# The Mamba mixer's gate tiles projected one pair earlier, with dt turned and summed inside the B and C units and the out projection begun in the last pair

### Which function is being tuned?

```python
def mamba2_mixer(h, ...):
    proj = h @ w_in                                   # z (2048), x (2048), B and C (4 groups x 128 each), dt (32)
    xc = silu(conv_b + sum(xin[:, k:k + L] * conv_w[k] for k in range(4)))
    dt = softplus(dt_raw + dt_bias); a = -exp(a_log)
    y, h_fin = ssd_scan(xs, dt, a, bm, cm, ssm0)      # chunks of 128: cumsum(dt*a), C.B^T, decay, states
    y = (y + d_skip[:, None] * xs) * silu(z)          # the gate
    y = y * rsqrt(mean(y * y over the 512 of a group) + eps) * gate_norm
    return y @ w_out, h_fin, conv_new
```

### What was edited?

The work is the same; its order and its place in PSUM change.

- **dt.** `turn_dt` moves from behind x0 to the middle of unit 6 of `b_and_c`, `b_c_product(0)` into the middle of unit 7, `cumulate` ahead of x0, and the products of groups 1 to 3 into x0, into z0 and behind z0. DVE's `keep_dt` and `mask_cb(0)` stand ahead of its waits for units 6 and 7; ACT's `keep_b` and `keep_cumulated` and the first exponentials are spread likewise. All groups now share banks 5 to 7, with bank 4 for dt.
- **Gates.** z0 is projected ahead of the pairs; in pair p PE projects x and z of pair p + 1. DVE evicts z of pair p + 1 and applies its gate (`gate`) before `gated(p)`.
- **Out.** Eight y tiles (`EARLY`) are split in pairs 12 to 15: `low_part` stands behind the gate. In the last pair PE does six of them for the first out tile where z stood, then the rest with `out_products`; `Y_ORDER` permutes `w_out`'s K tiles.

```diff
+EARLY = (0, 1, 2, 4, 5, 6, 9, 10)
+Y_ORDER = EARLY + tuple(t for t in range(NX) if t not in EARLY)
+SCALED = (0, 1, 2, 3, 4, 5, 6, 7, 9, 10, 8, 11)
...
                 for c in range(2 * GROUPS):                              # PE, b_and_c
                     pe.wait_ge(evicted, TILE["bc"] + c + 1)
-                    unit(PLAN["bc"] + c, 0, NK, (c + 1) % 2, tiles_of(xhi), tiles_of(xlo), 0, True, True)
+                    half_unit(PLAN["bc"] + c, 0, (c + 1) % 2, 0)
+                    if c == 6:
+                        turn_dt()
+                    if c == 7:
+                        b_c_product(0)
+                    half_unit(PLAN["bc"] + c, 0, (c + 1) % 2, 1)
...
             def turn_dt():
                 pe.wait_ge(dt_dve, 7)
...
                     turn_x(p, first)                                     # PE, body
-                    if more and not first:
-                        half_unit(n + 1, 2 * p, 0, 1)
-                    if not more:
-                        pe.wait_ge(evicted, m + 2 * p + 3)
-                        half_unit(n + 1, 2 * p, 0, 0)
+                    if more:
+                        half_unit(n + 2, 2 * p, 0, 1)
+                    else:
+                        pe.wait_ge(evicted, TILE["out"] + 2)
+                        out_products(0, 0, 4)
                     states(p, g)
...
+                cumulate()
                 pe.wait_ge(evicted, m)
                 half_unit(n, 0, 1, 0)
+                b_c_product(1)
                 half_unit(n, 0, 1, 1)
-                turn_dt()
-                b_c_products()
+                pe.wait_ge(evicted, m + 1)
+                half_unit(n + 1, 0, 0, 0)
+                b_c_product(2)
+                half_unit(n + 1, 0, 0, 1)
+                b_c_product(3)
...
+            def out_products(d, first, end):
+                n = PLAN["out"] + 2 * (first // NK) + d
+                pe.wait_ge(weights_lo, n + 1)
+                for i in range(first, end):
+                    pe.wait_ge(y_lo, i + 1)
...
             def mixer_out():                                             # PE
-                pe.wait_ge(evicted, TILE["out"] + 2)
-                residual("out", [NK, NK], tiles_of(yhi), tiles_of(ylo), y_lo, 0, kwise=True)
+                out_products(0, 6, 8)
+                pe.wait_ge(y_step, 5 * NX - 2)
+                pe.wait_ge(ss_final, NX)
+                out_products(1, 0, 4)
+                group_sum(GROUPS - 1, 6)
+                out_products(1, 4, 8)
+                out_products(0, 8, 12)
...
                     if more:                                             # ACT, body
-                        if not first:
-                            act.wait_ge(z_ready, p)
+                        act.wait_ge(z_ready, p + 1)
                         conv_act(p + 1 + 2 * GROUPS)
-                    split_hi(n + 4 if more else n + 3, 2 * p)
...
+                        split_hi(n + 5, 2 * p)
+                        if p >= 12:
+                            high_part(p - 12)
+                        if p == 14:
+                            high_part(3)
+                        gate(p + 1)
...
                         conv_out(xs, j + 2 * GROUPS)                     # DVE, body
-                    dve.wait_ge(units_done, n + 2 * p + (3 if more else 2))
-                    if p >= 3:
-                        dve.wait_ge(gsum_step, p - 2)
-                    dve.scalar_tensor_tensor(halves(yall[:, p, :]), out_of(0), 0.5, halves(rstd[:]), ALU.mult,
-                                             ALU.mult).then_inc(evicted, 1)
+                        evict_z(j)
+                        gate(j)
+                        if p >= 12:
+                            low_part(p - 12)
+                        if p == 14:
+                            low_part(3)
                     gated(p)
                     if more:
-                        weighted(p + 1, False)
-                        split_lo(n + 4, 2 * p)
+                        weighted(j, False)
+                        if p == 14:
+                            low_part(4)
+                            low_part(5)
+                        split_lo(n + 5, 2 * p)
...
-                    pool.wait_ge(evicted, m + 2 * p + (5 if more else 4))    # POOL, body
+                    if more:
+                        pool.wait_ge(evicted, m + 2 * p + 6)
                     if p:
                         add_square(p - 1)
...
-finish=range(p - 5, p - 4) if 5 <= p < 15 else range(10, 12) if p == 15 else ()
+finish=SCALED[p - 5:p - 4] if 5 <= p < 14 else SCALED[9:11] if p == 14 else SCALED[11:] if p == 15 else ()
```

More of the change, by code:

```diff
@@ L704, in turn_x @@
                 pe.wait_ge(conv_done, 2 * (2 * GROUPS + p) + 2)
-                if not first:
+                if first:
+                    pe.wait_ge(b_kept, 2 * GROUPS)
+                    pe.wait_ge(cb_kept, 2 * GROUPS)
+                else:
                     pe.wait_ge(hT_ready, p)
-                if not first:
                     pe.wait_ge(y_step, 5 * p - 2)
@@ L802, in heads @@
+                half_unit(n + 1, 0, 0, 1)
+                b_c_product(3)
                 for p in range(NX):
                     body(p, p // 4, first=p == 0, more=p < NX - 1, stats=p // 4 - 1 if p in (5, 9, 13) else None)
+            def out_products(d, first, end):
[3 more added lines that the diff above has]
+                    pe.wait_ge(y_lo, i + 1)
+                    t, cols = Y_ORDER[i], slice(i % NK * P, (i % NK + 1) * P)
+                    for a, (wt, y) in enumerate(((whi, yhi), (whi, ylo), (wlo, yhi))):
+                        for half in range(2):
+                            last = pe.matmul(acc[:, 2 * d + half, 0:HALF], wt[n % 2][:, cols],
+                                             y[:, t, half * HALF:(half + 1) * HALF],
+                                             start=i == 0 and a == 0, stop=i == NX - 1 and a == 2)
+                if end % NK == 0:
+                    last.then_inc(units_done, 1)
@@ L1138, in b_and_c @@
                     conv_act(c, acc_c)
+                    if c == 6:
+                        keep_b(0)
                     if c in (0, 3):
@@ L1224, in body, with gate @@
                     if more:
-                        if not first:
-                            act.wait_ge(z_ready, p)
+                        act.wait_ge(z_ready, p + 1)
                         conv_act(p + 1 + 2 * GROUPS)
-                    split_hi(n + 4 if more else n + 3, 2 * p)
-                    act.wait_ge(evicted, TILE["xz"] + 2 * p + (5 if more else 4))
-                    act.wait_ge(conv_done, 2 * ((p + 1 if more else p) + 2 * GROUPS) + 2)
-                    act.activation(th[:, 0:T], yall[:, p, :], ACT.Tanh).then_inc(z_tanh, 1)
-                    if more:
+                        split_hi(n + 5, 2 * p)
[4 more added lines that the diff above has]
+                        gate(p + 1)
                         square(p)
                         skip(p + 1)
+                        if p == 14:
+                            high_part(4)
+                            high_part(5)
                     if stats is not None:
                         group_rstd(stats, 3)
+                def gate(p):
+                    act.wait_ge(evicted, TILE["xz"] + 2 * p + 4)
+                    act.wait_ge(conv_done, 2 * (p + 2 * GROUPS) + 2)
+                    act.activation(th[:, 0:T], yall[:, p, :], ACT.Tanh).then_inc(z_tanh, 1)
                 def skip(p):
@@ L1242, in skip @@
                     act.activation(yd[:], xs[:], ACT.Copy, scale=column(G_D, p)).then_inc(skip_ready, 1)
+                keep_b(1)
                 split_hi(n + 2, 0)
-                keep_b()
+                keep_b(2)
+                exponentials(0)
                 conv_act(2 * GROUPS)
-                exponentials(0)
+                keep_b(3)
+                split_hi(n + 3, 0)
+                gate(0)
                 skip(0)
@@ L2104, in heads @@
                         sequence_b(p // 4)
-                    body(p, p // 4, first=p == 0, more=p < NX - 1, finish=range(p - 5, p - 4) if 5 <= p < 15 else range(10, 12) if p == 15 else ())
+                    body(p, p // 4, first=p == 0, more=p < NX - 1, finish=SCALED[p - 5:p - 4] if 5 <= p < 14 else SCALED[9:11] if p == 14 else SCALED[11:] if p == 15 else ())
                 add_square(NX - 1)
@@ L2207 @@
     ux, uz = units(wx), units(wz)
-    w_out = units(I["ssm_w_out"][0])
+    w_out = units(I["ssm_w_out"][0].reshape(NX, P, D_MODEL)[list(Y_ORDER)].reshape(D_INNER, D_MODEL))
     w_out[1:3] = w_out[2:0:-1].copy()
```

213 lines of the change are left out of this document (112 added, 101 removed).

### What does the profiler show before the change?

How to read it: one execution, slowest core, us unless ns; L and a number is a source line. 1 busy time by engine, 2 the same in 40 slices (tenths; PEclk the granted TensorE clock), 3 DMA queues, 4 the chain that set the end, 5 groups by cost and what they waited for, 6 DMA issues and landing times.

```text
span 2371.4 us, 45875 instructions
## 1 busy us (share of the span) xinstructions
PE 2289.3 (97%) x17251; PEld 2226.9 (94%) x17251; DVE 1674.5 (71%) x2615; ACT 1039.2 (44%) x1804; POOL 354.9 (15%) x312
## 2 busy tenths in 40 slices
PE   8999999989999899999999999999998899999997
PEld 8999999988888799999999999999997799999997
DVE  7999933668889844999952489996246459999622
ACT  5444522445666633444432344444236424444412
POOL 0000011214455422000012100000123240000011
PEclk9999999999999999999999999999999899999998
DMA  3222222335455422222222312222231012222222
GB/s 135 89 88 89 88 91 89 128 101 163 158 168 170 135 89 98 80 88 88 89 90 88 105 64 99 88 89 88 89 122 40 24 60 90 99 88 88 88 90 75
DMA packets 63653, 230.57 MB, mean 97 GB/s; under 512 B 7392, under 2 KB 7520, under 8 KB 63392
## 3 DMA queue, kind: packets, MB, share of 16 engines
q1 hardware_dynamic: 52560, 187.72, 23.0%
q0 software_dynamic: 10704, 41.10, 5.6%
q10 hardware_dynamic: 288, 0.37, 0.0%
HBM read 216.57 MB, written 14.56 MB: 97 GB/s over the span
## 4 chain that ended last, share of the span: by engine, by line
PE 79%; DVE 8%; issue 6%; ACT 4%; POOL 1%; DMA 1%; DVEq 0%; POOLq 0%; ACTq 0%; SPq 0%
PE psum L494 36%; PE psum L568 30%; PE psum L531 8%; ACT hhi L1010 1%; PE psum L728 1%; POOL probs L2135 1%; PE psum L723 1%; DVE part L1483 1%; DVE hloB L1478 1%; DVE cacc L1662 1%; DVE opraw_own L1445 1%; PE psum L922 1%; ACT th L1122 1%; DVE wlo L1413 1%; DVE wlo L1455 0%
## 5 line engine op out<-in xcount | busy, mean ns | idle before, releaser
L1413 DVE TENSOR_TENSOR wlo<-wraw,whi 128x1024 fp32r<-128x1024 f32 x197 | 270.0, 1371 | 323.1 <-ACT whi L974 318.6
L974 ACT ACTIVATE whi<-wraw 128x1024 fp32r<-128x1024 f32 x189 | 199.9, 1057 | 584.1 <-PE psum L494 557.5
L568 PE MATMUL psum<-Blo,whi 128*128 128x288 f32 x1216 | 363.0, 299 | 0.0
L568 PE MATMUL psum<-Bhi,wlo 128*128 128x288 f32 x1216 | 360.8, 297 | 0.0
L568 PE MATMUL psum<-Bhi,whi 128*128 128x288 f32 x1216 | 359.1, 295 | 0.0
L494 PE MATMUL psum<-hhi,whi 128*128 128x288 f32 x1408 | 304.0, 297 | 1.5 <-issue 1.3
L494 PE MATMUL psum<-hhi,wlo 128*128 128x288 f32 x1408 | 302.8, 296 | 0.0
L568 PE MATMUL psum<-Bhi,ophi_own 128*128 128x288 f32 x912 | 271.5, 298 | 13.4 <-DVE part L1483 7.7
L568 PE MATMUL psum<-Blo,ophi_own 128*128 128x288 f32 x912 | 269.2, 295 | 0.0
L568 PE MATMUL psum<-Bhi,oplo_own 128*128 128x288 f32 x912 | 268.5, 294 | 0.0
L568 PEld LDWEIGHTS psum<-Bhi,whi 128*128 128x128 f32 x1216 | 229.8, 189 | 0.0
(11 more groups left out here) (312 smaller groups left out, 5085.6 us busy)
## 6 DMA issues: line engine op xcount, KB each, us to landing
wraw<-w SPq DMA_DIRECT2D x349, 512.0 KB, 3.4
A<-cum_rows POOLq DMA_DIRECT2D x16, 576.0 KB, 4.0
h0s<-ssm_state POOLq DMA_DIRECT2D x16, 512.0 KB, 4.9
h0T<-ssm_state_t POOLq DMA_DIRECT2D x16, 512.0 KB, 5.2
ssm_s<-h0s POOLq DMA_DIRECT2D x16, 512.0 KB, 3.8
x<-x_in SPq DMA_DIRECT2D x8, 288.0 KB, 7.2
y<-ybuf SPq DMA_DIRECT2D x8, 288.0 KB, 2.7
kv_kept<-cache_kv POOLq DMA_DIRECT2D x1, 1920.0 KB, 8.9
```

The source lines that it names most:

```text
L568: last = pe.matmul(of_p[p], wt[:, cols], m[:, p, k, :], start=k == 0 and i == 0, stop=k == NK // 2 - 1 and i == 2)
L974: act.activation(whi[n % 2][:], wraw[RAW[n]][:], ACT.Copy).then_inc(weights_hi, 1)
L1413: dve.tensor_tensor(wlo[n % 2][:], wraw[RAW[n]][:], whi[n % 2][:].bitcast(F32), ALU.subtract).then_inc(weights_lo, 1)
```

### How fast was the old version?

| | |
|---|---|
| median of three runs | 2373.55 us |
| the profiled execution | 2373.24 us, its span 2371.4 us |
| PE busy | 2289.3 us, 97% of the span, 17251 matmuls |
| DVE / ACT / POOL busy | 71% / 44% / 15% |
| mean granted clock of TensorE | 0.984 |

### What was predicted before the run?

PE, busy for 97% of the span, was taken to bound the kernel. Entry −3.8, pairs +15.7 and tail +5.3 sum to +17.2 on the profiled 2373.24 us: 2390.4, forecast 2390, range 2373 to 2398.

### What happened to the run time?

Run time went up by 0.64%.

The changed kernel took 2387.64 us (median of four runs, 2385.7 to 2395.2), the kernel before 2372.78 us beside it (four runs): a ratio of 1.0064, 95% interval 1.0045 to 1.0083. Measured again with five runs it took 2390.17 us, ratio 1.0070 (1.0056 to 1.0084). It is slower by 15 to 17 us; the forecast was 2390, with 2373 to 2398 as its range.

A forecast was written before the change was run, and what follows sets the result against it.

The forecast's parts named there:

- the pairs: Pairs 1 to 13: the gate ahead of the PSUM reads delays `yo`, so `turn_x` waits; +15.7 us.
- the tail: Pairs 14, 15 and the first two out tiles: added 16.85, gone 11.55, so +5.3 us.
- Entry: Units 6, 7, x0, z0 and pair 0: old waits and halved clock go, dt's wait comes; −3.8 us.
- from pair 5 on I let the gate wait for both: Gate held until both GpSimd multiplications end, `yo` 4.95 after the eviction: a new 1.6 us wait in each such pair.
- rival A: GpSimd lets the gate in after the square alone: pairs +2.2, tail +2.4, total 2374.0 us; chance 0.16.
- Group norms: ACT's norms come later, ahead of the copies PE's `outputs` wants: 0.9 in pairs 9 and 13, 1.8 us.
- the one before the second out tile: PE waits there for pair 15's `yo`, about as long as the reads: 1.2 us.
- the last four y tiles: In the tail they follow ACT's norm and come from DVE slower than PE needs them: 2.2 us.
- the weights: Later out tiles' weights, split after the last y tiles in the tail: 0.8 us.
- The last group's sum: In the tail it wants product, square and POOL's addition in a row: 2.2 us, between 1.2 and 3.2.
- B: New waits halve the clock behind them, 1.5 us in each of nine pairs: 2403 us; chance 0.07.
- C: The entry slips: `states(0)` waits 3.9 again with 4.5 of halved clock behind, 2398 us; chance 0.07.

The follow-up runs named there:

- second trace: The changed kernel with nothing altered, profiled a second time: span 2388.4 us, 17.0 more than the kernel before.

### Why was the prediction right, and where its steps were not?

The time was forecast as 2390 and came as 2387.6 and 2390.2. The mechanism was right: the gate, held out by GpSimd ahead of the reads, makes `yo` late and `turn_x` wait. That the sum fits so closely is in part luck: two of its terms missed in opposite directions, the pairs by 2.75 to 3.3 us downwards and the tail by 4.35 to 6.65 upwards.

- **Entry, −3.8 forecast, −3.5 measured.** The second trace has −5. Each piece is there: the wait of 4.8 (forecast 4.9), the clock at half behind it (3.0 us in the first trace, 5.95 × 0.28 = 1.7 in the second, for the 2.45 charged), no wait for `cbuf`, `dend` or the first `xdd`. The two runs that moved dt's turn confirm the price: some 7 us come back once PE arrives after softplus has ended.
- **Pairs, mechanism right, share wrong.** For a gate that is held out twice the working is right to a few hundredths: `yo` came 636.76 − 631.80 = 4.96 after the eviction (forecast 4.95), and PE waited 1.60 (forecast 1.6). The step that failed is "from pair 5 on I let the gate wait for both": that held in four of nine pairs, five in the second trace. In the others rival A's price held: waits of 0.3 us or less, and 0.97 where a split of y stands behind the gate. Without pair 13's wait, which falls in the last stretch, the forecast was 13.35; 10.05 and 10.6 were measured.
- **What decides between the two.** I had taken for the rule and the earlier trace rows for the exception. Two rows were too few: in the trace of the kernel before, the sum with the skip asked while the square ran in each of the pairs 5 to 13, and took 0.64 to 0.69 us in seven of them. It was held through both multiplications only in pair 6 (2.81) and pair 9 (2.14), and only in these two did GpSimd's DMA issue run on past the eviction of z by more than 0.11 us, by 0.83 and 0.16. Pair 5, then pair 9 with GpSimd's issue (z's eviction ended at 705.98):

```profile
627.75 0.64 DVE L1789 TENSOR_TENSOR sqsum<-sqsum,yo 128x448 f32<-128x448 f32 x1
...
707.34 2.14 DVE L1789 TENSOR_TENSOR sqsum<-sqsum,yo 128x448 f32<-128x448 f32 x1
...
705.23 0.91 POOL L2066 DMA_DIRECT2D ssm_s<-h0s  x1
```

By the runs, too, a gate is held out through both only where GpSimd's DMA issue runs on for 0.14 us or more after the eviction, and never where GpSimd stood idle before its multiplications or waited between them. Why that is so stays open. The Trainium skill, "SBUF — State Buffer", section "SBUF: two separate sides", says that of VectorE and GpSimd the one that starts first holds the shared ports for its whole instruction while the other blocks. Blocked for one instruction is what all nine gates with GpSimd's added wait show (1.37 to 1.57 us); the four and the five gates that were held through both in the two traces without it are not explained by that.

- **Group norms, 1.8 forecast.** They came as waits at `states` (0.22 and 0.96 for pairs 9 and 13, 0.20 for pair 5), not at `outputs`: 1.4.
- **Tail, +5.3 forecast, mis-sized.** With pair 13's wait the forecast was 7.65, and 14.3 and 12 were measured. The wait of 7.47 (8.0), the one before the second out tile (1.02 for 1.2), the last four y tiles (2.1 for 2.2) and the weights (0.67 for 0.8) were right. Two sizes of the sum were off. The last group's sum, put at 2.2 within 1.2 to 3.2, waited 3.76, as VectorE's sum in pair 15 was held for 4.10; without that hold the wait was 0.3. And the clock: I charged one loss of 2.45 in the tail, where the trace has 1.7, 3.0 and 2.8, and the second trace 1.7, 1.75 and 1.5.
- **Rivals.** A described the way of four or five pairs in nine, but not the result. B, a halved clock behind each 1.6 us wait, did not come: 1.00 behind them. C did not come: `states(0)` did not wait.

Not settled: why this one profiled execution took 8 us more than the other three (2385.7 to 2387.9), which have no trace. The second trace, 5.0 us shorter, differs by 2.4 us in the tail, mostly in its clock, by 1.5 at the entry, and by 1.8 ahead of unit 6, where nothing was changed.

### What carries over to other kernels?

An instruction moved forward on an engine takes its contention with it: ask what GpSimd does at the new place, not only how long the instruction takes alone. A wait of one engine on its own last step can be worth more than it costs, when it opens a gap for a neighbour; here one such line gave 6 us. A step that goes ahead of others must arrive after its input: dt's turn, one unit later, turned a loss of 7 us into none. And one row that shows a hold is no rule: count the like places in the same trace that show none.

### What did the runs show of the hardware that was not expected?

- VectorE can be held out before GpSimd's multiplication begins. The sum of pair 15 asked at 845.57, during a DMA issue (845.44 to 846.35), and did not end for 4.10 us though the square began only at 846.36. With the stores issued behind the multiplications, sums beside such an issue took 0.62. What in GpSimd holds it that early was not found.
- Short waits of PE do not cost the clock alike: behind 1.6 to 1.7 us in the pairs it stayed at 1.00, behind 1.59 at dt's turn it was 0.67 over 5.25 us, and behind one and the same 3.76 us wait it was 0.80 in one trace and 0.88 in another of the same kernel.
